# Branch A's gated result written contiguously by VectorE in place and put into token order by ScalarE

## What was changed

`YA` now writes its bf16 result contiguously over the f32 `yq_` buffer that it reads (each channel group's product begins at the byte where its operand begins). A new ScalarE step `YP` copies each of the four channel groups from there into token order; it takes over the wait of `YA` on `d_pout1`, and everything that waited for `YA` of a quarter now waits for `YP`. For half 0 the copies of quarters 0 and 1 stand after `TH(0, 1)`, those of quarter 2 before `TH(0, 3)` and those of quarter 3 before the merge; for half 1 they come in the merge one step after the second part of `YA`.

```diff
                 if m == 4 and nxt:
                     pool.wait_ge(PE, at('pe_done', 'G', l, 1, 3, 3))
-                    pool.wait_ge(DVE, at('dve_done', 'ya', l, 1, 3, 3))
+                    pool.wait_ge(ACT, at('act_done', 'yp', l, 1, 3))
...
+        def product(hf, q):
+
+            return yq_[hf][q % (2 + 2 * hf)].rearrange("p a b -> p (a b)").bitcast(BF16).rearrange("p (a b) -> p a b", a=4)
...
-                            pe.wait_ge(DVE, at('dve_done', 'ya', l, hf, 3, 3))
+                            pe.wait_ge(ACT, at('act_done', 'yp', l, hf, 3))
...
+            def YP(hf, q):
+
+                nch = NCH[hf]
+                if hf and q == 0:
+                    act.wait_ge(S['d_pout1'], at('d_pout1', l, 3))
+                act.wait_ge(DVE, at('dve_done', 'ya', l, hf, q, 3))
+                for oc in range(4):
+                    scp(ya[hf][:, oc].rearrange("p (k t) -> p t k", t=8)[:, 2 * q:2 * q + 2, :],
+                        product(hf, q)[:, oc, 0:2 * nch].rearrange("p (t k) -> p t k", t=2), 'yp', l, hf, q)
...
                 if glu_step(s, 4) is not None:
                     TH(1, glu_step(s, 4))
+                if glu_step(s, 6) is not None:
+                    YP(1, glu_step(s, 6))
                 if glu_step(s, 1) is not None:
                     Z(1, glu_step(s, 1))
...
                 if t == 4:
                     TH(0, 1)
+                    YP(0, 0)
+                    YP(0, 1)
                 PX(t, 2)
                 PX(t, 3)
...
             Z(0, 3)
+            YP(0, 2)
             TH(0, 3)
+            YP(0, 3)
...
             def YA(hf, q, oa=0, ob=4):
                 nch = NCH[hf]
-                if hf and q == 0:
-                    dve.wait_ge(S['d_pout1'], at('d_pout1', l, 3))
                 for oc in range(oa, ob):
                     dve.wait_ge(ACT, at('act_done', 'th', l, hf, q, oc))
-                    vstt(ya[hf][:, oc].rearrange("p (k t) -> p t k", t=8)[:, 2 * q:2 * q + 2, :],
-                         th_[hf][oc][:, 0:2 * nch].rearrange("p (t k) -> p t k", t=2), 1.0,
-                         yq_[hf][q % (2 + 2 * hf)][:, oc, 0:2 * nch].rearrange("p (t k) -> p t k", t=2), ALU.add, ALU.mult, 'ya', l, hf, q, oc)
+                    vstt(product(hf, q)[:, oc, 0:2 * nch], th_[hf][oc][:, 0:2 * nch], 1.0, yq_[hf][q % (2 + 2 * hf)][:, oc, 0:2 * nch],
+                         ALU.add, ALU.mult, 'ya', l, hf, q, oc)
...
                 elif hf and q < 2:
-                    sp.wait_ge(DVE, at('dve_done', 'ya', l, 0, q + 2, 3))
+                    sp.wait_ge(ACT, at('act_done', 'yp', l, 0, q + 2))
                 elif q >= 2 and hf == 0:
-                    sp.wait_ge(DVE, at('dve_done', 'ya', l, 0, q - 2, 3))
+                    sp.wait_ge(ACT, at('act_done', 'yp', l, 0, q - 2))
...
             if nxt:
                 sp.wait_ge(PE, at('pe_done', 'G', l, 1, 3, 3))
-                sp.wait_ge(DVE, at('dve_done', 'ya', l, 1, 3, 3))
+                sp.wait_ge(ACT, at('act_done', 'yp', l, 1, 3))
...
             else:
                 sp.wait_ge(PE, at('pe_done', 'G', l, 1, 3, 3))
-                sp.wait_ge(DVE, at('dve_done', 'ya', l, 1, 3, 3))
+                sp.wait_ge(ACT, at('act_done', 'yp', l, 1, 3))
```

## What the kernel has to compute

```python
z = jax.nn.gelu(y)
out = z * jax.nn.sigmoid(z @ w_glu + b_glu)                 # branch A: y_a
...
merged = (gates[:, :, 0] * (y_a @ p['w_br_ssm'])
          + gates[:, :, 1] * (y_b @ p['w_br_gmlp'])
          + gates[:, :, 2] * (y_c @ p['w_br_pool']))
return merged @ p['w_o'], h_re, h_im, v_rows, pool_buf
```

## Where the time went without the edit

| | |
|---|---|
| time, median of 3 runs | 2751.8 us (2747.95 to 2753.21) |
| the profiled execution: its own time, its span | 2749.86 us, 2748.8 us |
| span of the eight cores | 2735.1 to 2748.8 us |
| busy, TensorE matmul | 2123.4 us (77%) |
| busy, VectorE (DVE) | 1924.5 us (70%) |
| busy, ScalarE (ACT) | 1390.9 us (51%) |
| chain of waits: DVE, PE, issue, ACT, DMA | 38%, 31%, 13%, 10%, 6% |

### Profiler output for the unedited kernel

The page is one execution under the profiler, slowest core; times in us unless marked ns, Lnnn a source line. Parts: engine busy times, 40 slices in busy tenths (PEclk is TensorE's granted clock), DMA queues, the critical chain, the costliest instruction groups (busy, mean ns, idle before and its releaser), DMA issues.

```text
span 2748.8 us, 40312 instructions; the slowest of 8 cores (2735.1 to 2748.8 us)
## 1 busy us (share of the span) xinstructions
PE 2123.4 (77%) x11824; PEld 1091.2 (40%) x11824; DVE 1924.5 (70%) x3666; ACT 1390.9 (51%) x2516; POOL 211.6 (8%) x405
## 2 busy tenths in 40 slices
PE   4665585678978989788886657787896999798885
PEld 2332242234533434444443323343453444354453
DVE  7888776655558974888645877576546895588854
ACT  2333242354368754877554342245436875387743
POOL 1210000000001100010002101000000110011000
PEclk9776697889989999899998767899998999899997
DMA  9343452733329630433227244382421952153212
GB/s 175 56 78 69 73 119 44 163 130 81 72 56 186 107 66 30 105 51 51 66 60 222 45 115 69 80 213 78 108 53 55 194 92 54 39 108 51 39 35 92
DMA packets 149445, 246.17 MB, mean 90 GB/s; under 512 B 28912, under 2 KB 94192, under 8 KB 146416
## 3 DMA queue, kind: packets, MB, share of 16 engines
q0 software_dynamic: 61648, 114.06, 27.1%
q1 hardware_dynamic: 87584, 129.55, 14.5%
HBM read 294.89 MB, written 62.71 MB: 130 GB/s over the span
## 4 chain that ended last, share of the span: by engine, by line
DVE 38%; PE 31%; issue 13%; ACT 10%; DMA 6%; DVEq 1%; ACTq 0%; SPq 0%; POOL 0%; POOLq 0%
DVE arena L323 19%; DVE arena L316 15%; PE psa L1934 8%; PE psa L931 7%; ACT arena L332 6%; PE psa L1928 4%; PE psa L963 3%; PE psa L937 3%; ACT arena L335 3%; DVE arena L1413 2%; DMA ud<-arena 1%; DMA arena<-res 1%; DVE arena L326 1%; PE psa L1816 1%; DMA arena<-xT 1%
## 5 line engine op out<-in xcount | busy, mean ns | idle before, releaser
L332 ACT ACTIVATE arena<-arena 128x384 f32<-128x384 f32 (+7 forms) x1186 | 775.8, 689 | 334.3 <-DVE arena L316 122.4
L323 DVE SCALAR_TENSOR_TENSOR arena<-arena 128x512 f32<-128x512 f32 (+9 forms) x1162 | 756.7, 701 | 116.9 <-ACT arena L332 47.0
L316 DVE TENSOR_TENSOR arena<-arena 128x512 f32<-128x512 f32 (+16 forms) x1274 | 669.0, 543 | 197.2 <-ACT arena L1828 104.6
L1928 PE MATMUL psa<-arena 128*128 128x384 bf16 (+1 forms) x3520 | 690.2, 358 | 108.0 <-ACT arena L335 105.7
L323 DVE SCALAR_TENSOR_TENSOR arena<-arena,psa 128x384 f32<-128x384 f32 (+1 forms) x400 | 241.4, 605 | 409.3 <-ACT arena L332 143.9
L1928 PEld LDWEIGHTS psa<-arena 128*128 128x128 bf16 x3520 | 347.5, 100 | 450.5 <-issue 174.8
L931 PE MATMUL psa<-arena 128*128 128x384 bf16 (+1 forms) x1920 | 414.7, 361 | 67.8 <-ACT arena L332 63.7
L335 ACT COPY arena<-psa 128x512 f32<-128x512 f32 (+5 forms) x664 | 271.8, 469 | 349.7 <-DVE arena L326 135.7
L332 ACT ACTIVATE arena<-psa,arena 128x384 f32<-128x384 f32 (+5 forms) x344 | 197.4, 597 | 357.6 <-PE psa L931 232.9
L1934 PE MATMUL psa<-arena 128*128 128x384 bf16 (+1 forms) x1760 | 349.3, 357 | 4.4 <-ACT arena L335 4.4
L931 PEld LDWEIGHTS psa<-arena 128*128 128x128 bf16 x1920 | 190.7, 101 | 251.0 <-issue 105.3
(11 more groups left out here) (68 smaller groups left out, 1019.4 us busy)
## 6 DMA issues: line engine op xcount, KB each, us to landing
arena<-w_up POOLq DMA_DIRECT2D x176, 256.0 KB, 3.9
arena<-w_gate POOLq DMA_DIRECT2D x32, 768.0 KB, 8.1
res<-arena SPq DMA_DIRECT2D x9, 1536.0 KB, 7.3
arena<-res SPq DMA_DIRECT2D x9, 1536.0 KB, 7.8
res<-arena SPq DMA_DIRECT2D x6, 2048.0 KB, 7.9
arena<-res SPq DMA_DIRECT2D x6, 2048.0 KB, 14.4
arena<-w_br POOLq DMA_DIRECT2D x32, 320.0 KB, 9.5
arena<-w_dn POOLq DMA_DIRECT2D x8, 1024.0 KB, 12.4
```

The costliest lines, as they stand in the source:

```text
L316: return dve.tensor_tensor(out, a, b, op).then_inc(DVE, n('dve_done', *point))
L323: return dve.scalar_tensor_tensor(out, a, s, b, op0, op1).then_inc(DVE, n('dve_done', *point))
L332: return act.activation(out, a, func, **kw).then_inc(ACT, n('act_done', *point))
L1928: x = pe.matmul(ps[:, 0:w], wup[sl_][:, k, :], xb[:, k, c0:c0 + w], start=k == 0, stop=k == KC - 1)
```

## A guess before measuring

Half 1's gating was taken as bound by VectorE in layer 0, by TensorE nearly as much in layer 1. Terms of +6, +1, +6 and +3 us made +16, +13 after VectorE's relief: 2765 us, between 2740 and 2781.

## Timing with the edit

Slower: a run takes 0.94% more time than it did.

| | before | changed |
|---|---|---|
| ratio of the times, with its 95% interval | 1 | 1.0094 (1.0053 to 1.0134) |
| the same as a time | 2751.8 us | 2777.7 us (2751.8 x 1.0094) |
| profiled execution: its time, span of the slowest core | 2749.86, 2748.8 us | 2768.00, 2767.0 us |
| busy VectorE, ScalarE | 1924.5, 1390.9 us | 1870.4, 1465.7 us |
| mean granted TensorE clock by core | 0.890 to 0.895 | 0.887 to 0.894 |

The kernel became slower by about 0.9%. Rows are those of the slowest core, core 1 in both kernels, unless another is named.

What follows compares the result with a forecast made beforehand.

Steps and rivals of the forecast that it cites:

- VectorE's price: ScalarE's copies at the 16-byte step: about 1.2 to 1.36 us each, against about 0.38 us without a penalty.
- The rival: ScalarE copies: about 0.4 us each, fitting idle time, VectorE's relief shortening both merges, 2743 us; faster given 0.33.
- Gating of half 1 in layer 0: Layer 0, half 1's gating: sixteen copies bring ScalarE to 40 us in a window of 37, about 6 us longer.
- Gating of half 1 in layer 1: Layer 1, half 1's gating: sixteen copies, about 21.8 us on ScalarE, nearly fit the window of 57; 1 us lost.
- The copies of quarters 2 and 3 of half 0 in series ahead of layer 1's merge: Ahead of layer 1's first gate activation: two quarters of about 4.7 us, less 3 us saved by `YA`, lose 6 us.
- The load of branch C's state: Pool load behind stores awaiting quarters 0 and 1: 9 us of copies, 3 saved; layer 1 loses about 3, layer 0 nothing.
- VectorE's relief elsewhere: VectorE's relief outside the other terms: a little taken off the sum, from +16 to +13 us.

## Afterwards

### Why the prediction was right, and which of its sizes were off

**Direction and main cause: right, and shown.** The kernel became slower by 0.94% (0.53% to 1.34%) because the cost of writing bf16 at a 16-byte step went with the store to ScalarE. The prediction, 2765 us, had no row for such a store on ScalarE and assumed VectorE's price, a guess that came true; measured, four copies of 288 elements take 5.34 us on ScalarE where two of VectorE's products took 2.71: 1.33 and 1.36 us each, 1.18 and 1.18 for 256 elements. With the copies written contiguously, so that the token order is left out, and everything else kept, a copy took 0.36 us and the profiled execution 2723.25 us; with the copies still in token order but two neighbours written together, 0.39 us and a ratio of 0.9891 (0.9829 to 0.9954). So the same idea is a gain of 1.1% or a loss of 0.9% by the order of one access pattern. The rival, that ScalarE writes at this step for 0.4 us and the kernel takes 2743 us, was wrong of the store as it stands.

**The size: 13 us forecast, 26 by the ratio, 15 by the medians of the cores in one profiled execution each.** That 13 and 15 lie so close is luck in part: one term was 6 us too small, another 3 us too large. Term by term, by the stages of those executions:

- Gating of half 1 in layer 0, forecast +6, because ScalarE's busy time and 16 copies, 40 us, do not fit into a window of 37: +5.6. Right: ScalarE was busy 36.74 of 42 us, and VectorE waited 3 to 5 us for it behind three of the four runs of copies.
- Gating of half 1 in layer 1, forecast +1, since ScalarE's 26.68 us and 21.8 us of copies fit into 57: +7.0. This is the term that was mis-sized. Busy time that fits in the window as a sum did not fit in its place: four copies, 5.3 us in one piece, stand in ScalarE's fixed order ahead of the merge's next gate activation, while three merge steps lasted 9.3 to 11.3 us before, 3.1 to 3.8 each. TensorE, whose banks are freed by that activation, waits. Its timeline in that stage, all its waits in those 64 us of the changed kernel:

```profile
1818.32 1.89 PE L935 MATMUL psa<-arena 128*128 128x512 bf16 x8 [1.40 <-ACT arena L332]
...
1830.99 3.22 PE L935 MATMUL psa<-arena 128*128 128x512 bf16 x8 [3.08 <-ACT arena L332]
...
1843.66 1.89 PE L935 MATMUL psa<-arena 128*128 128x512 bf16 x8 [1.87 <-ACT arena L332]
...
1854.02 3.42 PE L935 MATMUL psa<-arena 128*128 128x512 bf16 x8 [2.86 <-ACT arena L332]
```

and in the 57 us of the kernel before:

```profile
1813.07 1.02 PE L937 MATMUL psa<-arena 128*128 128x512 bf16 x4 [0.41 <-DVE arena L323]
...
1821.03 1.02 PE L937 MATMUL psa<-arena 128*128 128x512 bf16 x4 [1.10 <-DVE arena L323]
...
1824.35 1.02 PE L937 MATMUL psa<-arena 128*128 128x512 bf16 x4 [0.57 <-DVE arena L323]
...
1832.31 1.02 PE L937 MATMUL psa<-arena 128*128 128x512 bf16 x4 [1.10 <-DVE arena L323]
...
1841.82 1.02 PE L937 MATMUL psa<-arena 128*128 128x512 bf16 x4 [1.90 <-DVE arena L323]
```

  The waits were 5.1 us in all and for VectorE; they are 9.2 and for ScalarE, in fewer and longer pieces. After the two longest, of about 3 us, eight matmuls take 3.22 and 3.42 us instead of 1.89, another 2.9 us, at a granted clock near the lower of its two levels (1.2 and 2.4 GHz); after the waits of 1.40 and 1.87 us it stayed at the upper. 4.1 + 2.9 is the 7.0 lost; with contiguous copies in the same places the stage took 46.8 us against 52.7 before. Windows of the changed kernel, columns as in the earlier trace rows (the clock is the third number from the end):

```profile
1796.00:1830.00 34.00, 30.51 (x161) 15.43 (x159) 21.10 (x44) 24.88 (x32) 1.59 (x3) 1.00 1.00 225
1831.00:1834.00 3.00, 3.00 (x8) 1.11 (x9) 1.52 (x3) 2.91 (x6) 0.00 (x0) 0.55 0.99 216
1834.10:1850.00 15.90, 14.03 (x73) 6.92 (x72) 8.51 (x15) 12.20 (x16) 1.06 (x2) 1.00 0.54 109
1854.00:1858.00 4.00, 3.98 (x11) 1.53 (x12) 2.07 (x3) 0.85 (x2) 0.00 (x0) 0.57 0.46 109
```

- The copies of quarters 2 and 3 of half 0 in series ahead of layer 1's merge, forecast +6: +5.9, and +1.9 in the stage behind. Right in the main: with half 1 alone on ScalarE the two stages keep their 50.3 and 136.4 us. The copies of quarter 2 stand ahead of the last tanh activations, so the second half of the last gate's matmuls waits for ScalarE; those of quarter 3 stand ahead of the merge's first gate activation, which follows on them at once. Of the 1.9 us, 1.2 stay when the copies are short; why is open. TensorE, before and then changed:

```profile
1654.41 3.65 PE L847 MATMUL psa<-arena 128*128 128x256 bf16 x16 [2.31 <-ACT arena L332]
...
1652.82 1.86 PE L851 MATMUL psa<-arena 128*128 128x256 bf16 x8 [2.31 <-ACT arena L332]
1658.68 1.87 PE L851 MATMUL psa<-arena 128*128 128x256 bf16 x8 [4.00 <-ACT arena L332]
```

- The load of branch C's state, held in its queue until the copies of quarters 0 and 1 are done, forecast +3 in layer 1: nothing. Measured from the first matmul of the gating on the same core, ScalarE's copies behind that load start at 29.4 us instead of 27.1 and VectorE's product of quarter 2 at 35.9 instead of 33.6; but that product, now contiguous, ends at 38.6 against 38.3, and ScalarE's last GELU starts at 45.6 against 45.3. The shorter product takes the delay up.
- VectorE's relief elsewhere, forecast -3: the merge of layer 0 began 4.9 us earlier.

Each half carried its part: half 0 alone on ScalarE cost 0.65% (0.15% to 1.15%), half 1 alone 0.61% (0.08% to 1.13%). The ratio's 26 us and the 15 us of one profiled execution each both lie within the interval, which begins at +15. More recorded executions lie between them: over all cores with a granted clock of at least 0.885 the median span is 2760.2 us with the change (51 cores of 11 executions) and 2739.4 before (150 of 25), +20.8; half 0 alone is at +9.3 and half 1 alone at +11.8, which add up to it, and with two neighbours written together the kernel is at -20.8. Some of the rest comes with cores of a lower clock: of the three executions behind the ratio the longest, 2796.68 us, had four cores at 0.864 to 0.869.

### What to carry to other kernels

Before moving an expensive access to another engine, find out what of it is expensive: here it was the order of the store, which both engines pay alike, and on ScalarE letting the two neighbouring positions run innermost makes it cheap. Whether VectorE's own product in that order would do without the copies was not run; with a contiguous product and no copies the kernel took 2727.91 us at its shortest, 2724.03 with copies that write neighbours together, so little more is to be won that way. Work added to an engine that runs in fixed order is sized against the gap in which it stands, not against the idle share of the stage: four pieces of 5.3 us cost 7.0 us over a stage in which ScalarE stayed idle for 18 of 64 us.

### What the runs showed of the hardware

A store of 2-byte elements at a 16-byte step costs VectorE 1.36 us for 288 elements, against 0.41 us contiguous, and ScalarE 1.33 us, against 0.36. Two neighbouring elements per 16-byte step cost ScalarE 0.39 us: nearly the whole penalty goes, not half of it. In that order the copy's reads alternate between two places 256 or 288 bytes apart, which costs no more than the 0.03 us between 0.39 and 0.36. VectorE was not run with neighbours together. The Trainium skill, page "Advanced Engine Details and Errata", section "SBUF Cachelines", gives 16-byte lines and says "Need at least two hits on a cacheline to absorb SRAM access latency". By that rule one hit per line is dear and two are not, and the trace agrees: 1.33 against 0.39 us. Whether it is the second hit or the whole 4-byte word that counts here was not tried in these runs; elements of 4 bytes at a 16-byte step would tell.
